# Finishing the preceding pair before an extra tile, and issuing the extras' weight transfers first, in a sparse-expert stage

**Profile.** How to read it: one execution, slowest core, us unless ns; L and a number is a source line. 1 busy time by engine, 2 the same in 40 slices (tenths; PEclk the granted TensorE clock), 3 DMA queues, 4 the chain that set the end, 5 groups by cost and what they waited for, 6 DMA issues and landing times.

```text
span 1676.2 us, 23054 instructions
## 1 busy us (share of the span) xinstructions
PE 1552.3 (93%) x9664; PEld 1253.1 (75%) x9664; DVE 915.1 (55%) x1298; ACT 761.6 (45%) x1201; POOL 151.8 (9%) x202
## 2 busy tenths in 40 slices
PE   7999999999999999997999998989999999686676
PEld 6888888788887888875788888977999977333332
DVE  5545577745464554567644545796876765510102
ACT  6444554544364444466644444556755653111111
POOL 0000000100010000011100001050001000232320
PEclk9999999999999999999999999999999999798988
DMA  7555545555557455532345554432553248999996
GB/s 290 176 188 189 201 164 178 187 179 193 181 178 269 169 177 185 191 126 101 137 178 188 189 177 160 151 126 101 176 174 104 101 176 325 369 415 413 414 416 274
DMA packets 55366, 347.23 MB, mean 207 GB/s; under 512 B 10516, under 2 KB 10916, under 8 KB 15168
## 3 DMA queue, kind: packets, MB, share of 16 engines
q1 hardware_dynamic: 47520, 333.17, 53.8%
q0 software_dynamic: 7744, 12.61, 2.2%
HBM read 396.34 MB, written 9.96 MB: 242 GB/s over the span
## 4 chain that ended last, share of the span: by engine, by line
PE 78%; DVE 8%; DMA 7%; ACT 4%; issue 3%; POOL 1%; SPq 0%; DVEq 0%; POOLq 0%; ACTq 0%
PE A L424 31%; PE Y L454 20%; PE A L377 6%; PE A L362 4%; PE A L2985 4%; DMA raw<-experts,extra 2%; PE Y L3006 2%; DMA raw_whi<-experts 2%; DVE wlo L322 1%; PE A L438 1%; PE Y L393 1%; DMA raw<-stream 1%; ACT whi L311 1%; PE A L721 1%; DVE xn L521 1%
## 5 line engine op out<-in xcount | busy, mean ns | idle before, releaser
L322 DVE TENSOR_TENSOR wlo<-raw,whi 128x2048 fp32r<-128x2048 f32 (+1 forms) x226 | 496.9, 2206 | 246.2 <-ACT whi L311 245.3
L311 ACT ACTIVATE whi<-raw 128x2048 fp32r<-128x2048 f32 (+1 forms) x226 | 415.7, 1848 | 93.1 <-DMA raw<-stream 93.1
L424 PE MATMUL A<-whi,xh 128*128 128x512 f32 x768 | 308.5, 402 | 5.1 <-DVE wlo L322 5.1
L424 PE MATMUL A<-whi,xl 128*128 128x512 f32 x768 | 301.4, 392 | 0.0
L424 PE MATMUL A<-wlo,xh 128*128 128x512 f32 x768 | 300.8, 392 | 0.0
L424 PEld LDWEIGHTS A<-whi,xh 128*128 128x128 f32 x768 | 144.9, 189 | 34.2 <-DVE wlo L322 5.9
L424 PEld LDWEIGHTS A<-whi,xl 128*128 128x128 f32 x768 | 144.6, 188 | 31.7
L424 PEld LDWEIGHTS A<-wlo,xh 128*128 128x128 f32 x768 | 145.1, 189 | 28.4
L454 PE MATMUL Y<-whi,hh 128*128 128x512 f32 x352 | 140.8, 400 | 1.2 <-DVE hl L801 1.2
L454 PE MATMUL Y<-wlo,hh 128*128 128x512 f32 x352 | 139.4, 396 | 0.0
L454 PE MATMUL Y<-whi,hl 128*128 128x512 f32 x352 | 139.3, 396 | 0.0
(11 more groups left out here) (464 smaller groups left out, 2791.1 us busy)
## 6 DMA issues: line engine op xcount, KB each, us to landing
raw<-stream SPq DMA_DIRECT2D x216, 1024.0 KB, 4.9
raw_whi<-experts SPq DMA_DIRECT2D x39, 1024.0 KB, 26.5
raw<-experts SPq DMA_DIRECT2D x22, 1024.0 KB, 28.5
far<-experts SPq DMA_DIRECT2D x17, 1024.0 KB, 18.7
raw_x<-experts SPq DMA_DIRECT2D x12, 1024.0 KB, 28.5
xn<-experts SPq DMA_DIRECT2D x6, 1024.0 KB, 28.3
gains<-post_rows POOLq DMA_DIRECT2D x6, 512.0 KB, 4.7
far<-sums_at SPq DMA_DIRECT2D x4, 512.0 KB, 5.8
```

What stands on the lines that cost most here:

```text
L311: nc.scalar.activation(whi[:, n % RING, c], raw[:, n % RING, c], ACT.Copy).then_inc(hi_ready.sem, 1)
L322: nc.vector.tensor_tensor(wlo[:, n % RING, c], raw[:, n % RING, c], whi[:, n % RING, c].bitcast(F32), ALU.subtract).then_inc(lo_ready.sem, 1)
L424: ins = nc.tensor.matmul(bank, lhsT=lhs[:, kk, tok(t)], rhs=w[:, k, :], start=(kk == 0 and q == 0), stop=(kk == KD - 1 and q == 2))
```

**Timings so far.**

| | before |
|---|---|
| median of 3 runs | 1679.18 us (1676.22 to 1680.39) |
| the profiled execution | 1677.86 us |
| its span, first to last instruction | 1676.2 us |
| TensorE busy | 1552.3 us (93%) |
| VectorE, ScalarE, GpSimd busy | 915.1, 761.6, 151.8 us |
| mean granted TensorE clock | 0.972 |
| DMA over the span | 347.23 MB, 207 GB/s |

**Task.**

```python
# hier_moe, cut: 32 experts, hidden width 256, 2 experts for each token
for g in range(4):
    a = einsum('nd,edf->nef', hf, w_gate[g])
    u = einsum('nd,edf->nef', hf, w_up[g])
    act = silu(a) * u * combine[:, g, :, None]     # combine is 0 for experts not chosen
    out = out + einsum('nef,efd->nd', act, w_down[g])
```

**Modification.** Three loops take another order where pair q is an extra. The list of pieces follows TensorE: the down weights of the pair before an extra now come ahead of the extra's pieces. In the order of ordinary transfers nothing changes, since it leaves the extras out. TensorE ends the preceding pair (its transpose, the next pair's turn_rows, its down) before the extra's halves, and runs the halves, transpose and down of the extra in one go. ScalarE follows. GpSimd runs `weights` before `gather(q + 3)` and `scatter(q - 1)`.

```diff
@@ pieces_in_order
     for q in range(PAIRS):
-        order += [(q, 0), (q, 1)]
-        if q and not is_extra(q - 1):
-            order.append((q - 1, 2))
         if is_extra(q):
-            order.append((q, 2))
+            order += [(q - 1, 2), (q, 0), (q, 1), (q, 2)]
+        else:
+            order += [(q, 0), (q, 1)]
+            if q and not is_extra(q - 1):
+                order.append((q - 1, 2))
@@ gpsimd
                 for q in range(PAIRS):
+                    if q in extra_pairs[:-1]:
+                        weights(extra_pairs.index(q) + 1)
                     if q + 3 < PAIRS:
                         gather(q + 3)
                     if 0 <= q - 1 < SENT:
                         scatter(q - 1)
                     if q == 1:
                         weights(0)
-                    elif q in extra_pairs[:-1]:
-                        weights(extra_pairs.index(q) + 1)
@@ tensor
                 for q in range(PAIRS):
+                    if is_extra(q):
+                        turn_hidden(q - 1)
+                        turn_rows(q + 1)
+                        down(q - 1)
+                        half(q, 0)
+                        half(q, 1)
+                        turn_hidden(q)
+                        down(q)
+                        continue
                     half(q, 0)
...
                     if q and not is_extra(q - 1):
                         down(q - 1)
-                    if is_extra(q):
-                        turn_hidden(q)
-                        down(q)
@@ scalar
                 for q in range(PAIRS):
+                    if is_extra(q):
+                        hidden(q - 1)
+                        leave(q - 1)
+                        gate(q)
+                        hidden(q)
+                        leave(q)
+                        continue
...
-                    if is_extra(q):
-                        hidden(q)
-                        leave(q)
```

**After the run.** New time over old: 1.0098, so slower.

The changed kernel takes 1695.51 us in the median of four runs (1694.7 to 1696.59), the kernel before 1679.79 in the four beside them. The ratio is 1.0098, with a 95% interval of 1.008 to 1.0115: 1% slower, where 1697 us was forecast. The profiled execution took 1695.91 us with a span of 1694.2, which is 18.0 more than the span before.

What follows compares the result with a forecast made beforehand. Bound: the chain of extras' weights and down products, not bytes. 1485.9 + 4 x 24.5 + 3 x 29.2 puts D(21) at 1671.5, 19.0 later; with the tail unchanged 1697 us, range 1687 to 1706.

Steps and rivals of the forecast that it cites:

- The bound: The extras' chain sets the time: D(21), the end of the last extra's down product, moves from 1652.5 to 1671.5.
- The weights come no earlier: GpSimd already idled until D(q), the end of an extra's down product, so issuing weights first gains nothing.
- The gather lands at D + 13.0: gather(q+3), now issued about 3.5 us after the extra's down product ends (D), takes 9.5 us to land.
- One ordinary pair between, 24.5 us: Time from one extra's D to the next with one ordinary pair between: 13.0 + 0.1 + 4.1 + 3.6 + 3.7.
- Two between, 29.2 us: Time from one extra's D to the next with two ordinary pairs between: 13.1 + 16.1.
- the slow start: TensorE restarts at a lower clock after waiting: turn_rows and first product take 4.1 us, 2.2 at full level.
- rival "no change": TensorE's new waits lie over waits for the stream of ordinary weights and cost nothing; chance 0.07.
- D(4), + 2.7: First extra's down product ends at 1485.9 instead of 1483.2, as turn_rows(5), awaiting gather(5), now precedes down(3) and the halves.
- TensorE asks for the rows at D + 6: TensorE reaches turn_rows(e+3) about 6 us after extra e's down product and waits there until D + 13.0.
- DMA never ran dry up to 1649, and none of the ordinary weights should be late: Ordinary weights, though freed later, stay in time: DMA had a queue behind it and TensorE reaches them later.
- Rival "faster", 1675: Gathered rows land by about D + 7, so one-pair spacings fall to 20.4 us; -4.2 in all, chance 0.09.
- The rule of the Trainium skill: A GpSimd transfer takes about 2.0 us plus bytes over 436 GB/s, under 3 us for a 256 KB gather.

Runs made afterwards that it cites:

- order_only: The changed kernel with GpSimd's loop back in its old order (gather, scatter, weights), TensorE's new order kept; 1679.31 us, ratio 1.0004.
- half_before: The kernel before with the ordinary weights of the last two pairs loaded to half their width, 6 MB less; 1673.43 us, ratio 0.9970.

**Why the prediction was right.**

- *The bound*: right. D(21) was forecast at 1671.5 and lies at 1669.62 + 1.92 = 1671.5. That it fits to a tenth is luck, as the terms below show. The end behind it took 22.7 instead of 23.7 us, since it now follows TensorE's last pairs and the merge, not the scatter.
- *The weights come no earlier*: right; 0.8 us after D before and after.
- *The gather lands at D + 13.0*: right. Behind D(19) it was issued at D + 3.45 and took 9.29, D + 12.7.
- *One ordinary pair between, 24.5 us*: measured 25.4, 24.8, 24.5, 24.0, against 21.8 to 23.1 before.
- *Two between, 29.2 us*: measured 29.6, 26.8, 27.1. The term that was too large is the slow start (4.1 for turn_rows and half): twice it was 0.66 + 1.86 at the upper clock level, as TensorE had been fed in small batches until just before (granted clock 1.00 from 1550 to 1560 and from 1600 to 1610), and once 1.11 + 3.47 = 4.6, above my bound of 4.5. Before, these three took 21.1, 29.2 and 28.3, not 26.0 each. So the loss lies in the first alone, 8.5 us; the two others became 2.4 and 1.2 shorter, as the new order no longer ran into the idle stretches that they held. To that extent the rival "no change" was right.
- *D(4), + 2.7*: too small. It lies at 1489.3, + 6.0. Of this 0.8 is a later start of the whole stage (first gather at 1437.1 for 1436.3). The rest is in the rows: gather(5) is issued at 1465.54, landed after 11.04, and turn_rows, down and halves took 1.12 + 3.57 + 4.27 = 9.0 instead of 7.7.
- The sum held because the errors went against each other, which is luck: + 3.4 at D(4), - 3.3 in the seven spacings, - 1.0 at the end.
- *TensorE asks for the rows at D + 6*: wrong for the changed kernel. The late gate kept it away until about D + 10, and of each of its waits at most 2.4 us is booked to the gather (10.5 in seven). Nothing hung on this, as the later of the two decides.
- *DMA never ran dry up to 1649, and none of the ordinary weights should be late*: the first half is inexact. In the kernel before the DMA share was 0.72 from 1455 to 1460 and 0.87 from 1645 to 1650, and the last transfer landed only at 1664; in the changed kernel the DMA share falls to 0.92 and 0.93 in some stretches from 1550 on, 0.86 at 1650 to 1660, with the last issue at 1657 instead of 1634. The second half held: no wait of TensorE in the changed kernel names them.
- *Rival "faster", 1675*: its condition (rows in time) was made in order_only and gave 1679, not 1675. Its price at D(21) was about right (5.9 us earlier in the execution profiled, 4.2 forecast), though the gate is late there too. Its last term was wrong, the tail taken as unchanged: that took 30.1 us instead of 23.7.
- *The rule of the Trainium skill* ("DMA: Bandwidth & Descriptors", "Anatomy of one DMA — SWDGE (gpsimd) path": about 2 us plus the bytes) gives, as an estimate for 256 KB, 2.6 us and a landing near D + 6. Measured were 8.7 to 9.7 from issue to landing, issued behind two loads; the measurement decides.

**What to carry to other kernels.**

A step put ahead on an in-order queue is only ahead if it doesn't wait; where it waits, everything behind it is moved to that moment, so ask for each of these who needs it first. Here the weights gained nothing, since the queue had already been idle at that wait, and the gather, which had been free, became the last thing to land. And test the parts of a change apart and together. Here 5 and 0 us apart were 16 together: one part made the gather late, the other put its user ahead of work that used to hide it. And look for slack at the end before adding up delays: the same 7.5 us there hid most of the delay of a few late gathers, and could do so only once.

**What the runs showed of the hardware.**

A row of six or seven indirect transfers issued by GpSimd, 1.33 us apart, held other engines in the changed kernel: TensorE's products came in batches of 3 to 5 every 1.43 us, and ScalarE's next step ran 1.0 us after the last transfer had ended, 5 to 6 us later than its data. With a wait behind the third transfer the same step ran at D + 5.3 instead of D + 9.4, and what SyncE waited for without a known releaser went from 47.0 us (9 times) to 0.6 (once). In the kernel before, a row of five did not hold ScalarE (D + 4.2), in half_before it did (D + 8.2). What is shared (a path of semaphores or of instructions, for instance) was not tried.

Indirect transfers took long to land even where they moved next to nothing. If all 16 extra tiles had been used, their weights would be 48 MB; from 1440 us on GpSimd's queue moved 3.94 MB in the kernel before, gathers and scatters included. The extras' transfers landed after 7.7 us (`far`) and 9.3 us (`raw`) in the median all the same, the gathers after 9.5, beside ordinary weights at some 415 GB/s.

Equal 1 MB loads issued at 1634 took 28 to 30 us to land, though the DMA engines' mean share fell to 0.56 from 1650 to 1655 and to 0.39 from 1655 to 1660. The mean share alone did not tell when a transfer would be complete; which engines were still busy was not looked at.
